# A decoder step on eight cores: the first norm in two token halves, and other places for the adaLN sums in the turning of the keys

### What is the reference?

```
def modulate(h, shift, scale): return h * (1 + scale[:, None, :]) + shift[:, None, :]
def swiglu(h, w_in, w_out):
    a, b = jnp.split(h @ w_in, 2, axis=-1)
    return (jax.nn.silu(a) * b) @ w_out
cs = silu(c); ada = (cs @ w_ada[l] + b_ada[l]).reshape(B, N_ADA, D_MODEL)   # 9 vectors sh, sc, gt
h = modulate(rmsnorm(x, g_ffn1), sh1, sc1)                      # D_MODEL = 1024, 1024 + 64 tokens
x = x + 0.5 * gt1 * swiglu(h, w_ffn1_in, w_ffn1_out)            # D_FF = 2816
h = modulate(rmsnorm(x, g_mix), sh2, sc2); z = h @ w_in
x = x + gt2 * (sigmoid(g_A) * gmlp(z) + sigmoid(g_B) * mlstm(z)) @ w_out    # 4 heads
h = modulate(rmsnorm(x, g_ffn2), sh3, sc3)
x = x + 0.5 * gt3 * swiglu(h, w_ffn2_in, w_ffn2_out)
y = modulate(rmsnorm(x, g_final), shf, scf)
```

### What does the change do?

The first norm is made in two halves of 516 tokens. For each half ScalarE squares the 8 tiles into a buffer that holds them all; TensorE sums them with the squares as the stationary operand and one column of the constant matrix as the moving one (6 pieces of 86 tokens, 8 tiles each, 48 products), so that the means stand on partitions, 86 by 6; ScalarE takes their root, VectorE their reciprocal and lays it on a diagonal, and TensorE spreads it over the partitions again with 6 products; VectorE scales x from there. The loads of x's second half follow those of four adaLN groups and two operands, and its means follow the first block of products in TensorE's queue. Two early operands are loaded ahead of the first raw weights. The low part of T1 is made earlier, and that of B22 by VectorE in place of GpSimd. In heads 1 to 3 the sum of place `wq` stands ahead of the turning of the keys, that of `wu` in its middle, and that of `kT` behind it, where the three followed the turning and the scores.

```diff
-LO_AT = (1, 2, 3, 4, 5, 6, 7, 8)
+LO_AT = (1, 2, 3, 4, 6, 7, 8, 9)
 H_AT = {key: n + 1 for n, key in enumerate(H_ORDER)}
-LO_COUNT = {"B11": 4, "B21": 8, "T1": 9, "T2": 10, "T3": 11, "T4": 12}
+LO_COUNT = {"B11": 4, "T1": 5, "B21": 9, "T2": 10, "T3": 11, "T4": 12, "B22": 13}
+NC, CT = 6, TH // 6
...
+    def token_roots(half):
+        add(("mean", 0, half), 4 * half)
+        add(("rr", half), 4 * half, 4 * half + 1)
+
+    def ada_pair(r):
+        for g in (2 * r, 2 * r + 1):
+            add(("ada", g), 6)
+        for g in (2 * r, 2 * r + 1):
+            add(("adaT", g), 7)
+
+    token_roots(0)
+    ada_pair(0)
+    ada_pair(1)
+    add(("up", *UPS[0]))
+    token_roots(1)
+    add(("up", *UPS[1]))
+    ada_pair(2)
+    add(("up", *UPS[2]))
+    ada_pair(3)
+    for t, (i, b) in enumerate(UPS[3:]):
...
-        sq0 = [ar.put(f"x_squares{s}", [P, T], at=x_place["B22"] + 4 * T * s) for s in range(3)]
-        rr0 = ar.put("rr0", [P, T], at=x_place["B22"] + 12 * T)
+        sq0 = ar.put("x_squares", [P, KT, TH], at=x_place["B22"])
+        diag = ar.put("root_diag", [P, 2, NC, CT], at=x_place["T1"])
+        rcol = ar.put("root_cols", [P, 2, NC], at=x_place["T1"] + 8 * TH)
...
+            if kind == "score":
+                sp.wait_ge(*keys_turned(H - 1))
...
-                for k in range(KT):
-                    sp.dma_start(x0[:, k, :], I["xT"][k]).then_inc(x_in[k].sem, 16)
+                def x_load(half):
+                    c = slice(TH * half, TH * half + TH)
+                    for k in range(KT):
+                        if half:
+                            sp.wait_ge(*x_squared(k + 1))
+                        sp.dma_start(x0[:, k, c], I["xT"][k][:, c]).then_inc(x_in[k].sem, 16)
+
+                x_load(0)
                 for g in range(4):
                     ada_load(sp, g)
                 for q in range(2):
                     early_load(q)
+                x_load(1)
                 for g in range(4, 6):
                     ada_load(sp, g)
                 early_load(2)
                 for g in range(6, LEAD_G):
                     ada_load(sp, g)
-                early_load(3)
+                for q in range(3, EARLY):
+                    early_load(q)
                 raw_load(0)
-                for q in range(4, EARLY):
-                    early_load(q)
                 raw_load(1)
...
-                pool.wait_ge(*x_hi_done(HI_COUNT["B22"]))
-                pool.tensor_tensor(x_lo["B22"][:, :, :], x_part("B22"), x_hi["B22"][:, :, :].bitcast(F32), ALU.subtract).then_inc(*x_pool.up())
...
-                for k in range(KT):
-                    act.wait_ge(*x_in[k](16))
-                    if k >= 3:
-                        act.wait_ge(*x_sq_added(k - 2))
-
-                    act.activation(sq0[k and 1 + k % 2][:, :], x0[:, k, :], ACT.Square).then_inc(*squared.up())
-                for n, (t0, w) in enumerate(UNITS):
-                    act.wait_ge(*done("mean", 0, n))
-                    act.activation(rr0[:, t0:t0 + w], ps[:, n, 0:w], ACT.Sqrt, bias=eps_col[:, 0:1]).then_inc(*rms_done.up())
+
+                def x_squares(half):
+
+                    if half:
+                        act.wait_ge(*done("mean", 0, 0))
+                    for k in range(KT):
+                        act.wait_ge(*x_in[k](16 * half + 16))
+                        act.activation(sq0[:, k, :], x0[:, k, TH * half:TH * half + TH], ACT.Square).then_inc(*(squared if half else x_squared).up())
+
+                def token_root(half):
+                    act.wait_ge(*done("mean", 0, half))
+                    act.activation(rcol[0:CT, half, :], ps[0:CT, 4 * half, 0:NC], ACT.Sqrt, bias=eps_col[0:CT, 0:1]).then_inc(*rms_done.up())
+
+                x_squares(0)
+                token_root(0)
...
                     first_high(k)
                 op_high(1)
-                ada_copy(act, 4)
-                ada_copy(act, 5)
+                x_squares(1)
+                token_root(1)
                 for k in range(4):
                     shifted(k, 1)
                 s_copy(0)
+                ada_copy(act, 4)
+                ada_copy(act, 5)
                 shifted(4, 0)
                 shifted(5, 0)
                 op_high(2)
+                x_high("T1")
+                s_copy(1)
+                shifted(4, 1)
+                shifted(5, 1)
                 ada_copy(act, 6)
                 ada_copy(act, 7)
-                shifted(4, 1)
-                shifted(5, 1)
-                s_copy(1)
-                op_high(3)
                 for half in range(2):
                     shifted(6, half)
                     shifted(7, half)
-                x_high("T1")
+                op_high(3)
                 op_high(4)
...
-                for k in range(1, KT):
-                    dve.wait_ge(*squared(k + 1))
-                    if k > 1:
-                        dve.wait_ge(*x_sq_added.now())
-                    dve.tensor_tensor(sq0[0][:, :], sq0[0][:, :], sq0[1 + k % 2][:, :], ALU.add).then_inc(*x_sq_added.up())
-                for n, (t0, w) in enumerate(UNITS):
-                    dve.wait_ge(*rms_done(n + 1))
-                    dve.reciprocal(rr0[:, t0:t0 + w], rr0[:, t0:t0 + w]).then_inc(*rr_done.up())
-
-                def scaled(k):
+                def root_diags(half):
+
+                    dve.wait_ge(*rms_done(half + 1))
+                    link(dve, dve.reciprocal(rcol[0:CT, half, :], rcol[0:CT, half, :]), rr_done)
+                    dve.scalar_tensor_tensor(out=diag[0:CT, half, :, :], in0=bc(ident[0:CT, 0:CT], 1, NC), scalar=float(D),
+                                             in1=bc(rcol[0:CT, half, :], 2, CT), op0=ALU.mult, op1=ALU.mult).then_inc(*rr_done.up())
+
+                def scaled(k, half):
+
                     if k == 0:
-                        dve.wait_ge(*rr_done(NU))
-                    dve.tensor_tensor(x0[:, k, :], x0[:, k, :], rr0[:, :], ALU.mult).then_inc(*t0_done.up())
+                        dve.wait_ge(*done("rr", half))
+                    xs = x0[:, k, TH * half:TH * half + TH].rearrange("p (a n) -> p a n", a=2)
+                    dve.tensor_tensor(xs, xs, ps[:, 4 * half:4 * half + 2, 0:U], ALU.mult).then_inc(*t0_done.up())
...
+                dve.wait_ge(*made(5))
+                root_diags(0)
+                for k in range(4):
+                    scaled(k, 0)
                 pair_factors(0)
-                for k in range(3):
-                    scaled(k)
+                for k in range(4, KT):
+                    scaled(k, 0)
                 x_low_k("B11", 0)
-                scaled(3)
                 x_low_k("B11", 1)
                 pair_factors(1)
                 op_low(dve, 0)
                 for k in (2, 3):
                     x_low_k("B11", k)
                 op_low(dve, 1)
-                scaled(4)
-                scaled(5)
+                root_diags(1)
+                for k in range(KT):
+                    scaled(k, 1)
                 pair_factors(2)
-                scaled(6)
-                scaled(7)
                 dve.wait_ge(*h_made(H_AT[3, 1]))
                 t_raw("T1", x_part("B12"), x_part("B11"), ALU.subtract)
                 op_low(dve, 2)
+                x_low("T1")
                 pair_factors(3)
...
-                x_low("T1")
...
                         x_low("T4")
                         op_low(dve, 9)
+                        x_low("B22")
...
                     for a in range(4):
+                        if a == 2:
+                            mid_turn("wu", h)
...
                         conv_k(h)
                         conv_q(h)
+                        mid_turn("wq", h)
                         turn_keys(h)
                         for j in range(1, 9, 2):
                             keep_kw(h, j)
                         keep_v8(h)
-                        mid_turn("wq", h)
-                        mid_turn("wu", h)
+                        mid_turn("kT", h, 8)
                     score_args(h)
                     weigh(h)
-                    mid_turn("kT", h, 8)
                     mid_turn("score", h)
...
+                def token_means(half):
+
+                    for k in range(KT):
+                        pe.wait_ge(*(squared if half else x_squared)(k + 1))
+                        for j in range(NC):
+                            ins = pe.matmul(ps[0:CT, 4 * half, j:j + 1], sq0[:, k, CT * j:CT * j + CT], mean[:, 0:1],
+                                            start=(k == j == 0), stop=(k == KT - 1 and j == NC - 1), skip_group_check=True)
+                    finish(ins, "mean", 0, half)
+
+                def token_rows(half):
+
+                    pe.wait_ge(*rr_done(2 * half + 2))
+                    for j in range(NC):
+                        c = CT * (j % 3)
+                        ins = pe.matmul(ps[:, 4 * half + j // 3, c:c + CT], mean[0:CT, :], diag[0:CT, half, j, :], start=True, stop=True)
+                    finish(ins, "rr", half)
```

(57 more changed lines are left out.)

### Where does the old version spend its time?

How to read it: one execution, slowest core, us unless ns; L and a number is a source line. 1 busy time by engine, 2 the same in 40 slices (tenths; PEclk the granted TensorE clock), 3 DMA queues, 4 the chain that set the end, 5 groups by cost and what they waited for, 6 DMA issues and landing times.

```text
span 1264.1 us, 23530 instructions; the slowest of 8 cores (1251.7 to 1264.1 us)
## 1 busy us (share of the span) xinstructions
PE 1199.6 (95%) x9717; PEld 1169.7 (93%) x9717; DVE 915.3 (72%) x1641; ACT 420.8 (33%) x728; POOL 55.9 (4%) x51
## 2 busy tenths in 40 slices
PE   2779999999999999999999999999999989999997
PEld 1679999999999999999999999989989879999997
DVE  4787899999999998858999799856854756550003
ACT  4752222232222222334345354442331232220001
POOL 0110000000000000000012032030000000000000
PEclk9889999999999999999999999999999989999999
DMA  8817466764767566898763632734554555599950
GB/s 271 250 34 193 136 166 162 189 145 166 176 147 190 143 164 142 248 297 253 215 184 94 185 134 68 247 122 167 143 213 127 169 184 119 201 333 303 309 186 19
DMA packets 67146, 227.38 MB, mean 180 GB/s; under 512 B 8408, under 2 KB 9560, under 8 KB 54368
## 3 DMA queue, kind: packets, MB, share of 16 engines
q1 hardware_dynamic: 67040, 225.88, 61.3%
HBM read 202.76 MB, written 23.09 MB: 179 GB/s over the span
## 4 chain that ended last, share of the span: by engine, by line
PE 81%; DMA 8%; DVE 7%; SPq 3%; issue 1%; ACT 1%; DVEq 0%; ACTq 0%
PE ps L2374 19%; PE ps L2375 19%; PE ps L2376 19%; PE ps L2391 14%; PE ps L2707 3%; DMA dw_raw<-in_down_stream 3%; DMA op_raw<-in_up_stream 2%; PE ps L2601 1%; SPq L857 1%; DMA g_ops<-g_t 1%; DMA mid_raw<-in_ada_tiles 1%; DMA r<-in_down_stream 1%; DVE x_lo_T L1689 1%; PE ps L2533 1%; DVE dw_lo L1837 1%
## 5 line engine op out<-in xcount | busy, mean ns | idle before, releaser
L2374 PE MATMUL ps<-x_hi_T,op_hi 128*128 128x258 f32 x704 | 200.9, 285 | 7.1 <-DVE op_lo L892 6.2
L2375 PE MATMUL ps<-x_lo_T,op_hi 128*128 128x258 f32 x704 | 201.0, 286 | 0.0
L2376 PE MATMUL ps<-x_hi_T,op_lo 128*128 128x258 f32 x704 | 199.4, 283 | 0.0
L2374 PE MATMUL ps<-dg_hi,dw_hi 128*128 128x258 f32 x616 | 176.2, 286 | 5.7 <-DVE dg_lo L1839 4.4
L2375 PE MATMUL ps<-dg_lo,dw_hi 128*128 128x258 f32 x616 | 175.0, 284 | 0.0
L2376 PE MATMUL ps<-dg_hi,dw_lo 128*128 128x258 f32 x616 | 175.0, 284 | 0.0
L2374 PE MATMUL ps<-x_hi_B,op_hi 128*128 128x258 f32 x528 | 151.7, 287 | 7.0 <-issue 2.2
L2375 PE MATMUL ps<-x_lo_B,op_hi 128*128 128x258 f32 x528 | 150.8, 286 | 0.0
L2376 PE MATMUL ps<-x_hi_B,op_lo 128*128 128x258 f32 x528 | 150.5, 285 | 0.0
L2374 PEld LDWEIGHTS ps<-x_hi_T,op_hi 128*128 128x128 f32 x704 | 134.7, 191 | 7.9 <-issue 6.5
L2376 PEld LDWEIGHTS ps<-x_hi_T,op_lo 128*128 128x128 f32 x704 | 134.4, 191 | 0.0
(11 more groups left out here) (303 smaller groups left out, 2570.6 us busy)
## 6 DMA issues: line engine op xcount, KB each, us to landing
w_one<-in_w_stream SPq DMA_DIRECT2D x61, 1024.0 KB, 20.6
tile_raw<-in_ada_tiles SPq DMA_DIRECT2D x56, 512.0 KB, 4.9
up_raw<-in_up_stream SPq DMA_DIRECT2D x22, 1024.0 KB, 7.9
dg_raw<-g_ops SPq DMA_DIRECT2D x77, 258.0 KB, 3.8
mid_raw<-in_ada_tiles SPq DMA_DIRECT2D x32, 512.0 KB, 4.0
dw_raw<-in_down_stream SPq DMA_DIRECT2D x44, 256.0 KB, 4.6
g_ops<-hid SPq DMA_DIRECT2D x33, 258.0 KB, 3.7
g_ops<-g_t SPq DMA_DIRECT2D x33, 258.0 KB, 7.9
```

Of the source, the lines that this page charges most:

```text
L2374: pe.matmul(out, sh, mh, start=(first and j == 0), stop=False, skip_group_check=more)
L2375: pe.matmul(out, sh, ml, start=False, stop=False, skip_group_check=more)
L2376: ins = pe.matmul(out, sl, mh, start=False, stop=(last and j == end), skip_group_check=more)
```

### How fast was the old version?

| what | value |
|---|---|
| time, median of 3 runs | 1260.94 us (1259.94 to 1361.44) |
| profiled execution: its own time, its span | 1265.83 us, 1264.1 us |
| spans of the 8 cores | 1251.7 to 1264.1 us, granted clock 0.986 to 0.990 |
| TensorE busy | 1199.6 us, 95% of the span |
| VectorE, ScalarE, GpSimd busy | 915.3, 420.8, 55.9 us |
| TensorE busy in the stretches 0 to 20, 20 to 30, 30 to 60, 60 to 100 us | 0.00, 6.58, 22.32, 30.28 us |
| granted clock in 35 to 40, 40 to 45, 75 to 80, 85 to 90, 90 to 95 us | 0.84, 0.68, 0.73, 0.76, 0.56 |
| data rate in 20 to 30, 30 to 35, 35 to 40 us | 342, 285, 325 GB/s |
| longest chain share | TensorE 81%, DMA 8%, VectorE 7% |

### What did the forecast say?

TensorE, busy 95% of the span, was the bound, so only its waits could be regained. The beginning summed to about 0 (4 us gained to 7 us lost), the heads gave 6: 1261 - 6 = 1255 us, range 1248 to 1264 us.

### Faster or slower?

The kernel now needs 1.4% more time.

The changed kernel takes 1277.96 us, the kernel before 1260.44 us on the same chip: a ratio of 1.0142, 95% interval 1.0122 to 1.0162, so about 18 us slower. The profiled execution took 1277.96 us; its cores' spans are 1264.1 to 1276.1 us, against 1251.7 to 1264.1 us. Disturbed (slow) executions are left out of every ratio and mean in this document and of the times of the experiments.

The account below looks back on a forecast made before the run.

Parts of the forecast that it names:

- The first half: Beginning: first half of x lands about 7 us sooner; its 96 mean records, 8 to 14 us, hide under x's arrival.
- The second half: Beginning, TensorE's queue: 96 records, 8 to 14 us, and roots push products needing x's second half some 5 us back.
- VectorE's gain: VectorE, 58 to 90 us: gives back about 3.3 us, moves T1's 2.3 us forward, takes on B22's 2.3 us.
- the prediction's strongest counter-case: Beginning: second half's 96 records at half clock, some 20 us, hold everything back; loses 12 us, kernel takes 1267 us.
- The sums moved into the turning: Last but one head: two adaLN sums move into and behind key turning; nearly all of TensorE's 6.6 us wait goes.

### Why was the prediction wrong?

The prediction was 1255 us (1248 to 1264 us), the kernel takes 1278 us. The main cause of the outcome is the new beginning, which costs about 25 us: with the new beginning alone the kernel took 1284.9 us, 1.96% over before. In it, the roots of x's second half are made between the first and the second block of products, in TensorE's own queue, and all that follows waits.

- **The first half: right in direction, worth nothing.** It was forecast that the first four adaLN groups would no longer make TensorE wait, that the 6.64 us of reciprocals would vanish, and that the first half's mean products would hide under the arrival of x. The first two happened (no wait for a group; 0.19 us). The third did not: the last square was made at 14.71 us, and the 96 records of the 48 products, which took 14.44 us against 8 to 14 us forecast, ended at 21.70 us. Up to about 44 us TensorE of this core (core 1) kept the pace of the half clock: 0.147 us from record to record, 16 records of the adaLN pairs in 1.93 us, where before the first pair's 32 took 1.93 us. The first block of products started at 40.20 us, before it was 39.02 us. What the low pace costs here no run isolates.
- **The second half: the step that failed.** Its records were put at 8 to 14 us and took 11.60 us, so their price was right; what was wrong was to let them cost "some 5 us" of lateness. Records, root, diagonal and spreading stand one behind another from 45.00 to 60.76 us while VectorE idles for 13.28 us; the second block of products starts 13.9 us late (60.48 against 46.55 us) and the first raw sum that needs the second half, T1, 20.0 us late (69.93 against 49.95 us). With the second half's squares summed by VectorE, 12 records in place of 96, the second block came 6.4 us sooner and the first of the FFN's hidden rows, the first result behind the whole beginning, 6.5 us sooner, though the time fell by 1.1 us only, which is within its noise. With wide products added at that place the second block came 9.9 us later and the kernel took 13.6 us more.
- **The order behind it was not priced at all.** The last adaLN pair moved behind the third block, and the fourth operand's high part behind the shifts that need this pair; from the end of the third block to the start of the fourth it is 9.3 us in place of 1.0 us. With both put back, and the third operand's high part made earlier with them, the kernel took 1273.0 us, 5.0 us less. With this and both halves' squares summed by VectorE it took 1264.3 us, 0.11% over before (0 to 0.23%), the moved sums' gain included: records and order explain 15.1 of the 24.3 us by which the first hidden row is late. That the rest goes with the split itself is not shown.
- **VectorE's gain was there, and free time swallowed it.** The prediction counted 3.3 us given back and 2.3 us taken on for B22's low part, which VectorE now makes. The low part of T4 takes 2.30 us without GpSimd's subtraction beside it, 5.57 us with it; B22's takes 2.30 us, at 109.92 us. By the Trainium skill, "SBUF — State Buffer", section "SBUF: two separate sides", VectorE and GpSimd share a port pair that the one which starts first holds for its whole instruction, if VectorE's has two inputs in SBUF and GpSimd's reads SBUF. The trace agrees: GpSimd's subtraction ran from 81.13 to 85.76 us, VectorE's started at 82.37 us and ended at 87.94 us, 2.2 us after it (spans on GpSimd are rough). From the raw T1 to the end of this low part it was 38.0 us before and is 39.5 us now, so no time came back.
- **The clock was named only in the prediction's strongest counter-case, which was the better forecast and still too small.** In it the second half's records took some 20 us at half clock and held back all behind them, the beginning lost 12 us, and the kernel took 1267 us. That they hold back what follows is what happened; the size was not: the second half's 96 records took 11.60 us, and the first half's, all at the pace of the half clock, 14.44 us. The second means ran at a granted clock of 0.96 from 45 to 48 us and of 0.50 from 48 us on, and the second block still ran at 0.52. By the spacing at full clock (0.077 us) 96 records would take about 7.4 us, an estimate, so some 4 us of the 11.60 go with the clock. What it is worth in the whole time stays open: with wide products among the means, meant to keep it up, it fell too.
- **The sums moved into the turning: the mechanism was right, the size about right.** TensorE's wait of 6.64 us for the state's copy is gone; a wait of 3.37 us for the keys took its place. The moved sums were worth about 7 us in the changed kernel (1284.9 us without them against 1278.0 us) and 3.3 us in the kernel before (0.26% of 1260.8 us), where the mean of the eight cores still fell by 6.2 us; 6 us had been forecast. They hid part of the loss.

### What carries over to other kernels?

When a reduction moves from an idle engine to the one that sets the time, count its instructions, not its columns, and ask at which place of that engine's queue they stand: 48 products of one column cost 11.6 us between two blocks, where VectorE, idle then, adds the same squares in 5.5 us and leaves 6 products, and the next block starts 6.4 us sooner. An earlier first half is worth something only if the second half's chain, root and spreading included, ends before the next work in the queue is due. A change made of parts is best measured in parts: here a gain of 7 us in the heads stood over a loss of 25 us at the beginning.

### What did the runs show of the hardware?

The pace of the one-column products follows the granted clock. Busy time, clock and DMA of the changed kernel, core 1:

```profile
core 1: us, PE busy (x) PEld busy (x) DVE busy (x) ACT busy (x) POOL busy (x), PEclk, DMA share, GB/s
15.00:20.00 5.00, 5.00 (x36) 5.00 (x36) 0.00 (x0) 1.01 (x1) 0.00 (x0) 1.00 0.96 326
45.00:48.00 3.00, 3.00 (x41) 3.00 (x39) 0.00 (x0) 2.04 (x4) 0.00 (x0) 0.96 0.95 251
48.00:52.00 4.00, 4.00 (x29) 4.00 (x30) 0.00 (x0) 0.00 (x0) 0.00 (x0) 0.50 0.95 381
```

The counts include records that cross the edge of a stretch. From start to start, a record comes every 0.077 us up to 47.7 us, at the full clock (2.4 GHz), and every 0.147 us from 47.8 us on, at half (1.2 GHz). The Trainium skill, "TensorE: Matmul & The Clock Gate", section "LDWEIGHTS (loading the stationary operand)", puts a weight load at its columns divided by 1.2 in ns, which would be 72 ns for 86 columns, an estimate. At full clock the trace is close to that (77 ns), at half clock it shows about twice as much (147 ns).

The first of these lines prints a clock of 1.00, but its records come every 0.147 us too, the pace of the half clock, and the first block of products behind them ran from 40.20 to 44.2 us with matmuls 0.21 us apart, against 0.12 us later. The trace's own records of this core's clock begin only at 44.4 us, so the printed clock is not to be trusted before that; the spacing of like records tells the level.

The clock fell while TensorE had no gap: at about 48 us amid the one-column products, and at about 51 us in the run with wide products among them, where it stayed at half for some 20 us. A busy TensorE is no proof of a full clock. What the clock answers to, these runs do not tell.
